# A hybrid decoder layer on one core: another order for the gate and branch pieces inside the stick-breaking loop

### What does this kernel compute?

```python
def s5_mixer(...):
    ...
    y = jax.nn.gelu(y.reshape(B, L, S5_WIDTH)).astype(u.dtype)
    return y * jax.nn.sigmoid(y @ w_glu)

def stick_breaking_mixer(q, k, v):
    ...
        z = jnp.einsum('bqhd,bshd->bhqs', qb, kp)
        log_keep = jnp.where(causal, jax.nn.log_sigmoid(-z), 0.0)
        ...
        weight = jnp.where(causal, jnp.exp(jnp.minimum(z + r, 0.0)), 0.0)
        outs.append(jnp.einsum('bhqs,bshd->bqhd', weight, vp))

merge_g = jax.nn.sigmoid(proj[..., OFF_MG:].reshape(B, L, N_BRANCHES, D_MODEL))
merged = (merge_g[:, :, 0] * (o_a @ w_br_nsa[i])
          + merge_g[:, :, 1] * (o_b @ w_br_s5[i])
          + merge_g[:, :, 2] * (o_c @ w_br_sb[i]))
x = x + merged @ w_out[i]
```

### What was edited?

Only the order of the pieces and the turns that they are put in change; what is computed stays.

```diff
-        SB_FILLS = [(q, k) for q in range(4) for k in (range(10) if q == 0 else (0, 1, 2, 3, 8, 4, 5, 6, 7, 9))]
+        SB_FILLS = [(0, k) for k in range(8)] + [(1, 0), (1, 1), (0, 8), (1, 2), (0, 9)]
+        SB_FILLS += [(1, k) for k in (3, 8, 4, 5, 6, 7, 9)] + [(q, k) for q in (2, 3) for k in (0, 1, 2, 3, 8, 4, 5, 6, 7, 9)]
 
         def sb_fills(j):
 
             if j < FILL0 or j >= NJ:
                 return []
+            if j == FILL0:
+                return SB_FILLS[0:3]
             if j < FILL0 + 8:
-                return SB_FILLS[j - FILL0:j - FILL0 + 1]
-            rest = SB_FILLS[8:]
+                return SB_FILLS[j - FILL0 + 2:j - FILL0 + 3]
+            rest = SB_FILLS[10:]
             n, w, i = len(rest), NJ - FILL0 - 8, j - FILL0 - 8
             return rest[n * i // w:n * (i + 1) // w]
```

### What does the profiler show before the change?

One profiled execution on the slowest core, in us unless ns is written; L12 is line 12 of the kernel. 1 busy time (PEld: TensorE's weight loads), 2 busy tenths in 40 slices (PEclk: granted clock), 3 DMA queues, 4 the chain that ended last, 5 costly groups with the idle time before them and its releaser, 6 DMA issues.

```text
span 1377.9 us, 18687 instructions
## 1 busy us (share of the span) xinstructions
PE 1312.9 (95%) x7157; PEld 1056.9 (77%) x7157; DVE 800.3 (58%) x1297; ACT 514.3 (37%) x982; POOL 602.0 (44%) x395
## 2 busy tenths in 40 slices
PE   6999889999999889999989999999999999999998
PEld 5888556789787667666778888878888888888887
DVE  5896685632644886667636341287444543479952
ACT  6322553400122155554511010265545554463441
POOL 4213003134542310111148746267776777757662
PEclk9999999999999979999999999999999999999999
DMA  7530101031201120000155624151222211156344
GB/s 192 53 56 20 46 1 28 20 68 53 59 20 39 57 74 10 24 24 5 44 182 191 202 95 180 39 176 46 87 77 75 62 54 54 47 184 200 114 113 145
DMA packets 143672, 110.74 MB, mean 80 GB/s; under 512 B 41936, under 2 KB 116048, under 8 KB 143568
## 3 DMA queue, kind: packets, MB, share of 16 engines
q1 hardware_dynamic: 142784, 107.98, 26.8%
q10 hardware_dynamic: 800, 1.57, 0.5%
HBM read 86.33 MB, written 21.63 MB: 78 GB/s over the span
## 4 chain that ended last, share of the span: by engine, by line
PE 87%; DVE 7%; ACT 3%; issue 2%; DMA 0%; SPq 0%; ACTq 0%; DVEq 0%
PE ps L959 24%; PE ps L961 24%; PE ps L960 24%; PE ps L1500 2%; PE ps L1484 2%; PE ps L1217 2%; PE ps L1234 1%; PE ps L1465 1%; PE ps L1247 1%; PE ps L1467 1%; DVE merged L2288 1%; DVE hTl L2046 1%; PE ps L1078 1%; PE ps L1191 1%; PE ps L1417 1%
## 5 line engine op out<-in xcount | busy, mean ns | idle before, releaser
L959 PE MATMUL ps<-hTh,wh 128*128 128x512 f32 x784 | 314.7, 401 | 5.0 <-DVE hTl L2046 2.3
L961 PE MATMUL ps<-hTh,wl 128*128 128x512 f32 x784 | 306.2, 391 | 0.0
L960 PE MATMUL ps<-hTl,wh 128*128 128x512 f32 x784 | 305.9, 390 | 0.0
L919 POOL TENSOR_TENSOR wl<-raw,wh 128x512 fp32r<-128x512 f32 x162 | 235.3, 1459 | 154.7 <-ACT wh L1885 154.7
L823 POOL TENSOR_TENSOR wh<-raw,zero 128x1280 fp32r<-128x1280 f32 (+2 forms) x36 | 79.1, 2198 | 479.1 <-PE ps L961 475.1
L959 PEld LDWEIGHTS ps<-hTh,wh 128*128 128x128 f32 x784 | 147.7, 188 | 40.3 <-issue 9.3
L826 POOL TENSOR_TENSOR wl<-raw,wh 128x1280 fp32r<-128x1280 f32 (+2 forms) x45 | 128.7, 2861 | 102.6 <-ACT wh L1655 99.8
L959 PE MATMUL ps<-wh,hTh 128*128 128x512 f32 (+2 forms) x496 | 173.1, 349 | 0.0
L961 PE MATMUL ps<-wh,hTl 128*128 128x512 f32 (+2 forms) x496 | 173.0, 349 | 0.0
L960 PE MATMUL ps<-wl,hTh 128*128 128x512 f32 (+2 forms) x496 | 172.8, 348 | 0.0
L961 PEld LDWEIGHTS ps<-hTh,wl 128*128 128x128 f32 x784 | 147.3, 188 | 32.0
(11 more groups left out here) (377 smaller groups left out, 2338.3 us busy)
## 6 DMA issues: line engine op xcount, KB each, us to landing
raw<-in_w_in SPq DMA_DIRECT2D x35, 512.0 KB, 4.1
raw<-in_w_up SPq DMA_DIRECT2D x64, 256.0 KB, 2.8
arena<-in_w_down SPq DMA_DIRECT2D x32, 256.0 KB, 3.8
v_down<-arena SPq DMA_DIRECT2D x32, 256.0 KB, 2.6
raw<-v_down SPq DMA_DIRECT2D x32, 256.0 KB, 2.6
raw<-in_w_down SPq DMA_DIRECT2D x24, 256.0 KB, 2.9
merged<-in_x SPq DMA_DIRECT2D x8, 512.0 KB, 6.3
raw<-in_w_out SPq DMA_DIRECT2D x8, 512.0 KB, 3.7
```

The source lines that it names most:

```text
L919: eng.tensor_tensor(wlf[:, w_slot(n)], raw_piece(n), whf[:, w_slot(n)].bitcast(F32), ALU.subtract).then_inc(S("fw_split"), 1)
L959: mm(out_, ah, bh, start=first, stop=False, skip_group_check=True)
L960: mm(out_, ah, bl, start=False, stop=False, skip_group_check=True)
L961: return mm(out_, al, bh, start=False, stop=last, skip_group_check=True)
```

### How fast was the old version?

| what | before |
|---|---|
| median of three runs | 1381.66 us (1377.32 to 1382.63) |
| the profiled execution, its own time | 1379.6 us |
| its span | 1377.9 us |
| TensorE matmul busy | 1312.9 us (95%) |
| share of TensorE in the chain that ended last | 87% |
| ScalarE, GELU in its turn j = 5 | 2.00 us for two, a table load of 1.28 us before and one of 1.28 us after |
| TensorE idle from 120 to 400 us, waiting for a sigmoid (L1742), longest | 3.3 us |
| the same, waiting for VectorE's merge (L2285), longest | 2.8 us |

### What was predicted before the run?

TensorE sets the pace where the change acts, so only idle time removed can shorten the kernel: 2.8 + 1.5 + 0.1 = 4.4 us, from 1381.66 to about 1377.3 us, range 1372 to 1382.5.

### Faster or slower?

New time over old: 1.0024, so close to no change.

The changed kernel took 1383.72 us (median of 15 runs, 1381.68 to 1386.56), the kernel before 1380.02 us (15 runs, 1377.32 to 1382.66) in the same comparisons. The ratio is 1.0024, with a 95% interval of 1.0016 to 1.0032: slower by 2.2 to 4.4 us. The forecast was 1377.3 us.

A forecast was written before the change was run, and what follows sets the result against it.

The forecast's parts named there:

- The filled hole behind the GELU: In turn 5, two more pieces fill 2.8 us of TensorE's 3.31 us sigmoid wait and bring back 1.5 us of clock.
- The old wait of 2.79 us before the second branch product: TensorE's 2.79 us there go, as (1,2) and the start of turn 14 now lie in between.
- A new wait of 2.7 us: In turn 14, TensorE waits 2.7 us before (1,8) for bank 6, which VectorE frees by merging (0,9).
- The clock behind the new wait: After TensorE's wait before (1,8), the granted clock of 0.60 seen before comes back; net of the second part 0.1 us.
- the strongest way to the other side: The wait before (1,8) also holds up VectorE; next scans late, delay doubles, clock falls for longer: about 1384 us.

### Why was the prediction wrong?

The prediction was 1377.3 us, 4.4 us under before, in a range of 1372 to 1382.5 us. The kernel took 1383.72 us, beside 1380.02 us before.

**The main cause.** Moving the second branch product from turn 13 to turn 14 also moved the start of GpSimd's split of the next weight panel, which waits for that product, onto VectorE's widest scans and multiplications. The two engines' instructions waited for each other there, one by one: the two scans and the two multiplications took 8.3 us. VectorE's merge behind them came late, and TensorE, whose third branch product had been put into the same turn, stood 7.1 us for it. With the split alone held back, and every piece in its changed place, the scans and multiplications took 3.6 us, the wait 2.4 us, and the kernel 0.9979 of before (0.9967 to 0.9991) instead of 1.0024. It takes both, the late merge and a product that asks for it early: with the split early but the third branch product one turn later, VectorE was as slow, TensorE waited 1.1 us, and the kernel took 0.9979 of before (0.9964 to 0.9993).

**The filled hole behind the GELU: right in kind and size.** I said that two more pieces in turn 5 would fill 2.8 us of the 3.31 us and bring back 1.5 us of clock. The wait fell to 1.13 us, and a second one of 0.48 us in front of it went too, 2.7 us in all. The scores, the transposes, the gated unit's products and the piece's start behind it, which ran from 159.96 to 166.18 us, ran from 160.06 to 164.65 us: 1.6 us less, at a granted clock of 1.00 where it had been 0.72. With this part alone the stretch from the first to the last score matmul was 3.1 us shorter and the kernel took 0.9987 of before (0.9975 to 1.0).

**The old wait of 2.79 us before the second branch product: right.** I said that the change removes it, and it went.

**"A new wait of 2.7 us": the step that failed.** I said that the third branch product, (1,8), would wait that long for its PSUM bank, because VectorE still has to merge the second, (0,9), in that turn. Place and order were right, the size was not: it measured 7.14 us. I worked it out from VectorE's durations in the old trace, with GpSimd's split where it used to be, and asked only of TensorE and VectorE what the new order moves. The panel's split was started by the product that I moved. With the split out of the way the wait measured 2.4 us, and the part that I left out was 4.7 us. My own numbers, 6.0 us less 0.4 and 2.8, gave 2.8 and not 2.7 us. That the estimate for the order alone came near the 2.4 us has some luck in it: it used 2.96 us for two scans that took 2.35 us undisturbed.

**The clock behind the new wait: too small as well.** I let the old loss come back as it was. From the start of the product behind the wait to the start of the next gate piece TensorE took 6.1 us for what rows at a granted clock of 1.00 give as 3.4 us, so 2.7 us were lost; behind the old wait it was 1.5 us (5.1 for 3.6). This term was 1.2 us off.

**A term that was missing: 1.2 us** of waiting before a product with v. In the trace it stands where the next split, for q = 3, meets two multiplications (6.1 us instead of 1.3) and the copy behind them frees a bank late. It came with three pieces in turn 5 and not with one; that the split makes it was not run. It is most of why the changed order with the split for q = 2 held back, whose stretch was 3.4 us shorter than before, still fell short of the forecast 4.4.

**The sum over the stretch** from the first to the last score matmul, from rows of both traces (new wait, old wait, missing term, hole): waits 7.14 - 2.79 + 1.2 - 2.7 = +2.9 us, clock +1.2 - 1.6 = -0.4 us, together +2.5 us. The stretch measured 142.2 against 139.7 us, +2.5. That is within the 2.2 to 4.4 us that the timed runs give. The two profiled executions differ by 3.7 us; the other 1.2 us lie outside the stretch. The attention stage's product with v, from first to last, spans 196.4 us before and 198.8 us in the changed kernel, but also 199.3 us in a kernel that was faster than before (the second branch product moved alone, with the split held back), so I do not put that to the change.

**What I named as the strongest way to the other side** was near in size, 1384 us, but not in kind: I thought that VectorE would lose time standing for the product and that its next scans would come late. It did stand 3.15 us for it, but only after TensorE had waited, and its next scans then waited another 3.39 us for a sigmoid. That the number came near was luck. The rows that would have told of the split were in the old trace. Timeline of the kernel before, in the turn in which GpSimd's split for q = 3 met VectorE:

```profile
232.87 2.53 POOL L823 TENSOR_TENSOR wh<-raw,zero 128x1280 fp32r<-128x1280 f32 x1 [19.49 <-PE ps L961]
...
233.25 2.43 DVE L2319 TENSOR_TENSOR arena<-arena 128x256 f32<-128x256 f32 x1
...
235.48 2.96 POOL L826 TENSOR_TENSOR wl<-raw,wh 128x1280 fp32r<-128x1280 f32 x1
...
235.67 3.06 DVE L2319 TENSOR_TENSOR arena<-arena 128x256 f32<-128x256 f32 x1
```

Multiplications of this width took 0.41 us elsewhere; these ended 0.28 and 0.29 us after GpSimd's instructions. Even the scans of 2.96 us that I worked from were not undisturbed: GpSimd was splitting from 210.45 to 213.39 us there, and with the split elsewhere the same two take 2.35 us.

### What carries over to other kernels?

When a piece of work is moved, list who waits for its count, on every engine, and move those along on paper too. Here the loss was not in the moved product but in what its completion starts on an engine that looked idle for 77 us. A GpSimd instruction of 3 us released next to VectorE work on the critical path cost most of its length here (one multiplication took 3.30 us, where two take 1.26), and holding it back for one turn cost nothing, as its result was needed later; the same order was 0.24% slower with the split early and 0.21% faster with it late. And a row of VectorE that is several times the length of its equals can be a wait that the profile books as busy time: look at what GpSimd does in it.

### What did the runs show of the hardware?

- VectorE's scans and multiplications with two SBUF inputs, and GpSimd's splits, which read SBUF too, did not run side by side. Multiplications of 0.41 us took 2.43 and 3.06 us, a pair of short scans 3.91 instead of 0.77 us, and each such VectorE instruction whose end can be read alone ended 0.3 to 1.1 us after GpSimd's. The profile shows no idle time there.
- A merge that reads one operand from SBUF and one from PSUM was not held up: in the kernel before it took 0.69 us at 208.08 us, beside GpSimd's instruction from 208.05 to 210.37 us, and 0.68 us at 205.48 us with GpSimd idle. That is what the Trainium skill, SBUF — State Buffer, in SBUF: two separate sides, has in its condition of two SBUF inputs.
- Waits of TensorE of 2.4 us and more in front of a branch product cost more than their length here: 2.8 us of idling were followed by 1.5 us lost to the lower clock, 2.4 us, with the split held back, also by 1.5 us (4.9 for 3.4), 7.1 us by 2.7 us, and 1.1 us, behind the GELU, by none, as the granted clock from 160 to 170 us was 1.00.
